# Reordered first loads, adaLN columns computed ahead of the query chunks, and a gather ring of 16 slots in a two-layer PEER decoder

**Profile.** The page is one execution under the profiler, slowest core; times in us unless marked ns, Lnnn a source line. Parts: engine busy times, 40 slices in busy tenths (PEclk is TensorE's granted clock), DMA queues, the critical chain, the costliest instruction groups (busy, mean ns, idle before and its releaser), DMA issues.

```text
span 1843.9 us, 18054 instructions
## 1 busy us (share of the span) xinstructions
PE 1503.5 (82%) x6060; PEld 896.4 (49%) x6060; DVE 1366.3 (74%) x3210; ACT 578.2 (31%) x1282; POOL 513.5 (28%) x564
## 2 busy tenths in 40 slices
PE   1989999878877787877879998997777887778786
PEld 0889888333333333333368998943333333333332
DVE  5888989877677777765578989996777767777554
ACT  2455653222221212222245655431212222221222
POOL 0000013433333333333300000243333433333330
PEclk9899999989889899889999999999899999898998
DMA  8677769999999999999947776899999999999994
GB/s 351 224 253 264 256 234 415 422 421 421 422 421 422 421 421 422 420 421 422 422 184 246 244 263 252 344 418 421 422 421 421 421 421 421 422 421 422 421 422 178
DMA packets 104637, 675.84 MB, mean 367 GB/s; under 512 B 12000, under 2 KB 12128, under 8 KB 32352
## 3 DMA queue, kind: packets, MB, share of 16 engines
q0 software_dynamic: 80640, 587.24, 77.7%
q1 hardware_dynamic: 23904, 87.45, 13.4%
HBM read 673.59 MB, written 1.05 MB: 366 GB/s over the span
## 4 chain that ended last, share of the span: by engine, by line
DMA 46%; PE 31%; DVE 16%; ACT 3%; issue 2%; SPq 1%; DVEq 0%; ACTq 0%
DMA big<-pairs,big 29%; DMA late<-pairs,big 17%; PE yac L636 12%; PE acc L421 9%; PE pg L421 4%; DVE big L1086 2%; DVE wsp L400 2%; DVE big L941 1%; DVE late L1086 1%; PE acc L521 1%; ACT big L793 1%; SPq L447 1%; DMA big<-ada 1%; ACT wsp L392 1%; DVE big L1005 1%
## 5 line engine op out<-in xcount | busy, mean ns | idle before, releaser
L636 PE MATMUL yac<-big 128*128 128x512 f32 x1184 | 572.6, 638 | 135.6 <-ACT big L793 135.6
L636 PE MATMUL yac<-late,big 128*128 128x512 f32 x864 | 429.6, 652 | 113.8 <-ACT big L793 113.8
L636 PEld LDWEIGHTS yac<-big 128*128 128x128 f32 x1184 | 234.7, 203 | 466.2 <-issue 272.6
L1272 POOL DMA_INDIRECT big<-pairs,big x296 | 284.6, 962 | 441.5 <-PE yac L636 400.2
L636 PEld LDWEIGHTS yac<-late,big 128*128 128x128 f32 x864 | 175.4, 208 | 365.2 <-issue 206.3
L1272 POOL DMA_INDIRECT late<-pairs,big x216 | 203.0, 940 | 369.4 <-PE yac L636 319.2
L421 PE MATMUL acc<-hs,wsp 128*128 128x256 f32 x2208 | 284.6, 288 | 6.1 <-ACT big L737 5.9
L421 PEld LDWEIGHTS acc<-hs,wsp 128*128 128x128 f32 x2208 | 272.1, 193 | 11.8 <-ACT big L737 9.3
L1086 DVE CUSTOM_DVE_ANT_0 big<-big,acc 128x1024 f32<-128x1024 f32 x148 | 179.0, 1220 | 115.9 <-DMA big<-pairs,big 115.6
L784 ACT ACTIVATE big<-big 128x4 f32<-128x4 f32 (+1 forms) x138 | 28.3, 205 | 714.3 <-DVE big L1086 714.3
L793 ACT ACTIVATE big<-con,big 128x128 f32<-128x128 f32 x512 | 164.7, 390 | 247.6 <-DVE big L1101 247.4
(11 more groups left out here) (135 smaller groups left out, 1048.2 us busy)
## 6 DMA issues: line engine op xcount, KB each, us to landing
raw<-stream SPq DMA_DIRECT2D x140, 512.0 KB, 4.7
big<-ada_pairs POOLq DMA_DIRECT2D x48, 1024.0 KB, 7.0
big<-ada SPq DMA_DIRECT2D x16, 512.0 KB, 15.1
big<-pairs,big POOLq DMA_INDIRECT x296, 21.5
late<-pairs,big POOLq DMA_INDIRECT x216, 21.6
big<-subkeys SPq DMA_DIRECT2D x2, 1024.0 KB, 13.5
x<-xT SPq DMA_DIRECT2D x1, 1024.0 KB, 7.9
outT<-big SPq DMA_DIRECT2D x1, 1024.0 KB, 3.8
```

The lines of the kernel that those rows point to most:

```text
L636: mm = pe.matmul(yac[:, 2 * t + w, :], diag(n), row(n)[:, D + w * 512:D + (w + 1) * 512], start=(n % (SLOTS // TT) == 0), stop=(n % (SLOTS ...
L1272: g.indirect_dma_start(row(n), None, pairs, bass.IndirectOffsetOnAxis(ap=col(Q_IDX + n).bitcast(U32), axis=0)).then_inc(row_in[n % RING], 16)
```

**Old kernel.**

- time, median of 3 runs: 1845.38 us (1843.22 to 1846.47)
- profiled execution: its own time: 1845.76 us
- its span in the profile: 1843.9 us, 18054 instructions
- busy PE / DVE / ACT / POOL: 1503.5 (82%) / 1366.3 (74%) / 578.2 (31%) / 513.5 us (28%)
- DMA: 675.84 MB, mean 367 GB/s
- DMA queue of the gathers and `ada_pairs`: 587.24 MB
- chain that ended last: DMA 46%, PE 31%, DVE 16%, ACT 3%
- one adaLN column on DVE (L941): 1219 ns mean, 112 of them
- one low-part split on DVE (L400): 1193 ns mean, 136 of them
- loads of stream chunks: 140 of 512 KB, 4.7 us median to landing
- loads of subkeys: 2 of 1024 KB, 13.5 us median to landing

**Task.**

```python
c_act = silu(c)
for l in range(2):
    mod = c_act @ ada_w[l] + ada_b[l]                  # 6 x 1024 values: 48 columns of 128
    shift1, scale1, gate1, shift2, scale2, gate2 = split(mod, 6)
    h = rms_norm(x, norm1_g[l]) * (1 + scale1) + shift1
    q_a, k_a, v_a, q_b, k_b, v_b, g_a, g_b = split(h @ w_in[l])
    y_a = sliding_window_attention(rope(q_a), rope(k_a), v_a, sinks[l])
    y_b = stick_breaking_attention(q_b, k_b, v_b)
    merged = sigmoid(g_a) * (y_a @ w_branch_swa[l]) + sigmoid(g_b) * (y_b @ w_branch_sb[l])
    x = x + gate1 * (merged @ w_out[l])
    h2 = rms_norm(x, norm2_g[l]) * (1 + scale2) + shift2
    # PEER: 8 heads, 16 picks each out of 128 x 128 experts
    s = (h2 @ w_q[l]) . sub_keys[l];  expert_idx, gates = top16(product of top16 s)
    act = gelu(sum_d u[l][expert_idx] * h2)            # rows of 1024, gathered per token
    x = x + gate2 * sum(gates * act * v[l][expert_idx])
return rms_norm(x, final_g)
```

**Patch.** The first loads are issued in the order in which they are needed, under separate semaphores, and the first 16 adaLN columns are worked in pairs as they land, with the reciprocal and two low splits between them; the third chunk of a layer is split after its normalised source. `ada_pairs` of layer 0 wait until the first columns are in. Seven more adaLN columns fall into the attention steps, and none into the PEER query chunks; the last layer computes only the 32 columns that it uses. The buffers of `ada_pairs` become two more ring slots, so the ring has 16, with the order of reuse in `CYCLE`. Two parts of the first top-k move one step earlier. The second half of `h2_by_tokens` follows the fourth pick. The last layer no longer loads four chunks beyond the stream, layer 1's subkeys are loaded in its attention stage, and two of its first four chunks after the last gather of layer 0 has landed.

```diff
-ADA_STEPS = tuple(range(24))
+ADA_STEPS = tuple(sorted(tuple(range(24)) + (9, 11, 13, 15, 17, 20, 22)))
-ADA_WQ = (0, 0, 4, 5, 10, 11)
-TOPK_WQ = ((1, 0, 0), (2, 0, 1), (3, 0, 2), (3, 0, 3), (6, 1, 0), (7, 1, 1), (8, 1, 2), (9, 1, 3),
+ADA_N_OUT = 7
+TOPK_WQ = ((1, 0, 0), (1, 0, 1), (2, 0, 2), (2, 0, 3), (6, 1, 0), (7, 1, 1), (8, 1, 2), (9, 1, 3),
...
-RING = 14
+RING = 16
 LATE = 6
 RING_BIG = RING - LATE
+RING_LOW = 8
+FIRST = RING - 2
+CYCLE = [0, 1, 2, 3, 14, 15, 4, 8, 9, 10, 11, 5, 6, 7, 12, 13]
+SLOT_OF = [n if n < FIRST else CYCLE[(n - FIRST) % RING] for n in range(SLOTS)]
+USES = [[n for n in range(SLOTS) if SLOT_OF[n] == r] for r in range(RING)]
...
         def row(n):
-            r = n % RING
+            r = SLOT_OF[n]
+            if r < RING_LOW:
+                return col(r * ROW, ROW)
             if r < RING_BIG:
-                return col(r * ROW, ROW)
+                return col(B_ADA + (r - RING_LOW) * ROW, ROW)
             return late[:, r - RING_BIG, :]
...
+        def ada_columns(L):
+            return N_ADA if L + 1 < depth else N_ADA2
...
-            sp.dma_start(con[:, :], consts).then_inc(inputs_in, 16)
-            sp.dma_start(x[:, :], xT).then_inc(inputs_in, 16)
-            sp.dma_start(cact, cB).then_inc(inputs_in, 16)
-            sp.dma_start(cosT[:, :].bitcast(I32), pos).then_inc(inputs_in, 16)
-            sp.dma_start(fg[:, :], final_g).then_inc(inputs_in, 16)
+            sp.dma_start(cosT[:, :].bitcast(I32), pos).then_inc(con_in, 16)
+            sp.dma_start(con[:, :], consts).then_inc(con_in, 16)
+            sp.dma_start(cact, cB).then_inc(c_in, 16)
...
-            for a in range(N_ADA1):
-                sp.dma_start(ada_first(a), ada[a, :, :]).then_inc(first_ada_in[a // 4], 16)
-                if a % 4 == 3:
-                    sp.dma_start(raw[:, a // 4, :], stream[a // 4, :, :]).then_inc(landed[a // 4], 16)
+            def load_first(k):
+                for a in (k, KD + k):
+                    sp.dma_start(ada_first(a), ada[a, :, :]).then_inc(first_ada_in[k], 16)
+            load_first(0)
+            load_first(1)
+            sp.dma_start(x[:, :], xT).then_inc(x_in, 16)
+            sp.dma_start(par[:, :], params[0, :, :]).then_inc(params_in, 16)
+            load_first(2)
+            load_first(3)
+            load(0, 0, 0, 0)
+            load_first(4)
+            load_first(5)
+            load(1, 0, 0, 0)
+            load_first(6)
+            load_first(7)
+            load(2, 0, 0, 0)
+            load(3, 0, 0, 0)
+            sp.dma_start(fg[:, :], final_g).then_inc(gain_in, 16)
+            sp.dma_start(col(B_SUB, 2 * CH), subkeys[0, :, :]).then_inc(subkeys_in, 16)
             for L in range(depth):
-                if L:
-                    sp.wait_ge(topk_done, L * UNITS)
-                sp.dma_start(par[:, :], params[L, :, :]).then_inc(
-                    params_in, 16)
-                sp.dma_start(col(B_SUB, 2 * CH), subkeys[L, :, :]).then_inc(
-                    subkeys_in, 16)
-                for i in range(SPLITS // 4):
-                    for c in range(4):
-                        load_next(L, RAW + c, i)
+                for n in range(RAW, SPLITS):
+                    load_next(L, n)
+                    if L and n == M_QB:
+                        sp.dma_start(col(B_SUB, 2 * CH), subkeys[L, :, :]).then_inc(subkeys_in, 16)
+                if L + 1 < depth:
+                    load_next(L, SPLITS)
+                    load_next(L, SPLITS + 1)
+                    sp.wait_ge(topk_done, (L + 1) * UNITS)
+                    sp.dma_start(par[:, :], params[L + 1, :, :]).then_inc(params_in, 16)
+                    rows_landed(sp, L, SLOTS - 1)
+                    load_next(L, SPLITS + 2)
+                    load_next(L, SPLITS + 3)
...
-                pe.wait_ge(acc_free, nth(L, EVACS, EVACS + 2))
-                h2_by_tokens(1)
                 for n in range(SLOTS):
                     add_pick(L, n)
+                    if n + 1 == GROUP:
+                        pe.wait_ge(acc_free, nth(L, EVACS, EVACS + 2))
+                        h2_by_tokens(1)
...
                 if L == 0:
-                    for m in range(AHEAD):
-                        act_high(act, L, m)
+                    act.wait_ge(x_in, 16)
                     squares(0, KD)
                 root(nth(L, 2, 1))
+                if L == 0:
+                    act_high(act, L, 0)
+                    act_high(act, L, 1)
                 act.wait_ge(mod_ready, nth(L, 1, 1))
                 modulated(L, 0)
+                act_high(act, L, 2)
...
                     if L + 1 < depth and GROUP_OF[g][1] == SLOTS - 6:
-                        act.wait_ge(slot_done, nth(L, SLOTS, SLOTS - 8))
+                        act.wait_ge(slot_done, nth(L, SLOTS, USES[RING_BIG + 1][-1] + 1))
                         act_high(act, L + 1, 0)
                         act_high(act, L + 1, 1)
-                    if L + 1 < depth and GROUP_OF[g][1] == SLOTS - 4:
-                        act.wait_ge(slot_done, nth(L, SLOTS, SLOTS - 7))
-                        act_high(act, L + 1, 2)
...
+            def inverse(norm):
                 dve.wait_ge(rms_done, norm)
                 d.link(v.reciprocal(rms, rms))
+            def normalised(norm, gain, low=None):
+                if norm > 1:
+                    inverse(norm)
+                else:
+                    dve.wait_ge(mod_ready, 1)
                 for k in range(KD):
...
             def ada_next(L, a):
+                if a >= ada_columns(L):
+                    return
...
-            for a in range(N_ADA1):
-                dve.wait_ge(first_ada_in[a // 4], 64)
-                d.mark(ada_column(ada_first(a), modn[:, a:a + 1]))
-            d.clear()
+            for k in range(KD):
+                dve.wait_ge(first_ada_in[k], 32)
+                for a in (k, KD + k):
+                    d.mark(ada_column(ada_first(a), modn[:, a:a + 1]))
+                if k == 4:
+                    inverse(1)
+                if k == 5:
+                    dve_low(dve, 0, 0)
+                if k == 6:
+                    dve_low(dve, 0, 1)
             for L in range(depth):
                 if L == 0:
-                    for m in range(AHEAD):
-                        dve_low(dve, L, m)
+                    d.join()
                     next_mods(L)
                 source(L, 0, 0)
+                dve_low(dve, L, 2)
                 d.clear()
                 for m in range(M_QB):
...
-                    if s in ADA_STEPS:
-                        ada_next(L, ADA_HEADS + ADA_STEPS.index(s))
+                    for n, step in enumerate(ADA_STEPS):
+                        if step == s:
+                            ada_next(L, ADA_HEADS + n)
...
-                dve.wait_ge(ada_free, nth(L, N_ADA, 24))
-                d.link(v.tensor_tensor(mod[:, N_ADA1:40], mod[:, N_ADA1:40], par[:, N_ADA1:40], ALU.add))
+                dve.wait_ge(ada_free, nth(L, N_ADA, N_ADA2))
+                d.link(v.tensor_tensor(mod[:, N_ADA1:48], mod[:, N_ADA1:48], par[:, N_ADA1:48], ALU.add))
...
-                    ada_next(L, ADA_OUT + c)
+                    if c < ADA_N_OUT:
+                        ada_next(L, ADA_OUT + c)
...
-                    for n, step in enumerate(ADA_WQ):
-                        if step == c:
-                            ada_next(L, N_ADA - len(ADA_WQ) + n)
...
-                dve.wait_ge(ada_free, nth(L, N_ADA, N_ADA))
-                d.link(v.tensor_tensor(mod[:, 40:48], mod[:, 40:48], par[:, 40:48], ALU.add))
+                dve.wait_ge(ada_free, nth(L, N_ADA, ada_columns(L)))
...
-                            if GROUP_OF[g][1] == SLOTS - 2:
-                                dve_low(dve, L + 1, 2)
...
+                    if L and a < SA:
+                        pool.wait_ge(slot_done, (L - 1) * SLOTS + USES[RING_LOW + a // AP][-1] + 1)
...
                         ada_in[a // AP % AB], 16)
-                for a in range(0, N_ADA, AP):
+                if L == 0:
+                    pool.wait_ge(first_ada_in[KD - 1], 32)
+                for a in range(0, ada_columns(L), AP):
...
+                    r = SLOT_OF[n]
+                    before = USES[r].index(n) - 1
+                    if before >= 0:
+                        pool.wait_ge(slot_done, L * SLOTS + USES[r][before] + 1)
+                    elif RING_LOW <= r < RING_BIG:
+                        pool.wait_ge(ada_free, L * N_ADA + ada_columns(L))
+                    elif RING_BIG <= r < RING_BIG + W:
+                        pool.wait_ge(chunk_done, (L + 1) * SPLITS + r - RING_BIG + 1)
+                    elif r >= RING_BIG + W:
                         pool.wait_ge(h2tok_done, L * TT + TT)
-                    if n >= RING:
-                        pool.wait_ge(slot_done, L * SLOTS + n - RING + 1)
                     g.indirect_dma_start(row(n), None, pairs,
```

(61 more changed lines are left out.)

**Forecast.** The prediction took the start to be bound by loads and VectorE's work behind them, the gather stage by DMA bytes over rate: 1845.4 - 11.5 - 2.6 - 10 + 3 = 1824 us, range 1814 to 1835.

**Effect.** The kernel needs nearly the same time, 0.43% less.

| | before | after |
|---|---|---|
| time, median | 1844.62 us (6 runs, 1843.22 to 1846.47) | 1837.64 us (6 runs, 1833.23 to 1839.10) |
| ratio | | 0.9957, 95% interval 0.9946 to 0.9968 |
| profiled execution: its own time | 1845.76 us | 1833.23 us |
| its span | 1843.9 us | 1831.4 us |
| DMA moved | 675.84 MB | 665.35 MB |

The kernel became faster by 7 us, a third of the 21 us forecast; its time lies above the range of 1814 to 1835 us. The profiled execution is the fastest of its six; a second profile of the same kernel stands under the experiments.

The account below looks back on a forecast made before the run.

Parts of the forecast that it names:

- The start: Before layer 0's first projection: other loads kept from landing first, fewer columns behind the last load, splits in waits; 11.5 us off.
- The first gather comes about 1.3 us sooner in each layer: Gather stage: VectorE's first indices come one 1.2 us split sooner, about 1.3 us per layer, 2.6 us in the sum.
- Bytes over rate: Gather stage: length is bytes over DMA rate (424 GB/s) from the first gather; 2.1 MB fewer, 5 us off each layer.
- 12.6 us forecast for both gather stages: Both gather stages: 2.6 us from earlier first gathers plus 10 us from loads no longer carried there.
- Two more ring slots, or h2 turned over a few picks later, cannot speed it up: Gather stage: DMA is the limit (share 1.02, 424 GB/s), so neither edit gains any time.
- Seven more columns in the attention steps: Layer 0's attention: seven more 1.2 us columns, five in layer 1, mostly fitting the slack; 3 us added in all.
- VectorE's slack: Attention steps: VectorE is busy 78.34 of 90 us; most of the added columns should fit the rest.

**Why the forecast of 1824 us was wrong.**

The main cause: in the first lap of the ring DMA runs dry. The ring is the set of buffers (slots) for the gathers, and its first lap is the gathers issued before any slot is used again. Only 14 gathers can be issued until TensorE has finished pick 0, and in the changed kernel they have landed before that. In its first profile DMA fell from 421 to 57 GB/s in layer 0 and to 27 GB/s in layer 1. The missing DMA time, which is what the bytes not moved would have taken at 421 GB/s, was 10.8 us in both layers together in that profile and 13.2 us in a second one, against 1.2 us in the kernel before. With the last h2 transposes (the second half of `h2_by_tokens`) back ahead of the picks and 16 slots filled before the first reuse, it shrank to 1.3 us and the kernel took 1825.90 us instead of 1835.95.

Point by point:

- **The start, forecast at 11.5 us: right.** The first projection moved from 50.07 to 38.75 us (11.3 us), and both parts are near what was forecast. The last of the first columns landed at 33.0 us instead of 38.5 (GpSimd, which waits for them, goes on at 33.00), with fewer bytes ahead of them. From there to the projection it was 5.8 us instead of 11.5, with one pair of columns left to work and most of the splits and the reciprocal done in the waits. This is most of the gain that is left.
- **The first gather comes about 1.3 us sooner in each layer: right as an event, worth nothing.** From a layer's second first-projection stage (PE L521 before, L554 after) to the first gather it was 268.08 - 244.76 = 23.3 us and is 258.29 - 236.34 = 22.0 us; `TOPK_WQ` in the diff moves three parts of the first top-k one step earlier, not two. But pick 0 did not come sooner against that mark: its dot products began 59.3 us behind it (304.07 - 244.76) and now begin 60.0 us behind (296.30 - 236.34). VectorE has six adaLN columns (7.3 us) less in this stage, but its low splits waited 9.0 us for ScalarE's high parts instead of 1.3, and the top-k of the third unit follows the last split. So earlier gathers only filled the ring sooner. Pick 14's gather, the first that needs a freed slot, left 48.7 us behind the first instead of 45.2: 1.4 us because the first came earlier, 0.7 because pick 0's dot products came later, and 1.5 because pick 0 then took TensorE longer (2.3 us before, 3.8 after, from its first matmul to that gather).
- **Bytes over rate: the step that failed.** The prediction took the length of the gather stage as its bytes over 424 GB/s, from the first gather on, and took 5 us off in each layer for 2.1 MB of loads that go. The rate held in the steady stage (423 GB/s), yet a second gate, the first freed slot, was left out. Loads that go in the first lap leave a hole, a stretch with hardly any DMA, of nearly their own length. When the last layer loaded its four unused chunks again (2.1 MB, 5 us), the time rose by 1.1 us only, its gather stage took 698.5 us instead of 698.8, and its missing DMA time fell from 6.6 to 1.7 us. Of the 12.6 us forecast for both gather stages with their query chunks, 2.4 us came in the first profile (2.9 gained in layer 0, 0.5 lost in layer 1), and none in the second (1.1 gained, 1.3 lost). In layer 0 only the two chunks (1 MB) left the first lap: before, the subkeys were issued at 810.34 us, in the steady stage, which DMA fills. That layer 0 did 2.4 to 3.4 us better than layer 1 fits this, but it was not tried by itself. With the holes closed the two stages gained 12.1 us (7.3 and 4.8, where 6.3 each were forecast): the size was right for a stage without the hole in the sum, less so in each layer.
- **"Two more ring slots, or h2 turned over a few picks later, cannot speed it up": wrong, for the same gate.** As the change uses them the two slots could not help: the reuse order gives the first lap only 14 slots, as before, since the two slots over the activations now wait behind pick 3. With 16 slots filled before the first reuse and the transposes ahead of the picks, the kernel took 1825.90 us, 5.9 us less than with the transposes put back alone (1831.78 us). And h2 turned over later slowed it. The transposes had filled TensorE's idle time ahead of pick 0. Without them it stood still for 5.27 us and began pick 0 at the lower clock, 1.2 GHz; with the transposes put back alone, the clock stayed at 2.4 GHz and the kernel took 4.2 us less than the changed one. The Trainium skill (TensorE: Matmul & The Clock Gate, "What's actually happening") calls the throttled clock the default state, which activity releases. The trace agrees, with 0.50 granted behind the idle time and 1.00 where the transposes ran.
- **Seven more columns in the attention steps, forecast at 3 us in all: about right.** From first projection to second norm, layer 0 took 187.7 us before and 190.6 and 190.9 us in the changed kernel's two profiles (2.9 and 3.2 us more), and 192.5 to 194.2 us in three variants of it (slots, transposes or loads changed once more). Layer 1, which computes only 32 columns, took 187.0 us before and 186.1 to 186.7 in all five. But where the forecast had VectorE's slack as the limit, the longer waits are for loads. The waits of VectorE for `ada_pairs` in layer 0's stage, before and then after (engine, line, what it waited for: us in total, times, longest):

```profile
DVE big L941 <- DMA big<-ada_pairs: 3.7, 2, 2.9
```

```profile
DVE big L982 <- DMA big<-ada_pairs: 10.1, 7, 4.0
```

  And from the chain of waits after:

```profile
167.34 7.90 DMA big<-ada_pairs
...
210.51 8.20 DMA big<-ada_pairs
```

  Two buffers of two columns are refilled in about 8 us each, and steps that take two columns empty them faster than that; VectorE, which works in order, then holds back the splits behind. That these waits set the extra time is read from the chain; it was not tried by itself.

So of the 12.5 us by which the first profile's span is shorter, 11.3 are the start and 2.4 the two gather stages, less 2.6 for both layers ahead of their second norms. The other 1.4 us lie behind the start of the last norm, where the same 16 matmuls took 2.21 us at a granted clock of 1.00 instead of 3.69 at 0.54; no run shows what caused that. The second profile's span is 9.7 us shorter, with no gain in the gather stages, and the medians differ by 7.0 us.

**What to carry to other kernels.**

A stage that DMA fills in its steady state still has a start: count how many transfers can be issued before the first buffer comes free, and compare the time that they last with the time at which it does. In this kernel, bytes removed from the first lap and gathers moved earlier paid only when that first reuse moved too, or when more buffers were filled before it. And before work is moved out of an engine's idle time ahead of a critical step, look at the clock that the engine would then start with.

**What the runs showed of the hardware.**

Loads that nobody needed cost next to nothing where DMA would otherwise be dry: 2.1 MB more in layer 1 changed the time from 1835.95 to 1837.06 us, with intervals that overlap, and the gather stage that they lie in from 698.8 to 698.5 us. And 3.74 us of transposes put into TensorE's idle time ahead of the first pick let that pick end earlier without starting earlier: the 512-column matmuls behind them took 0.44 us on average instead of 0.54, and the gather that waits for the pick left 47.5 us behind the first one instead of 49.4.
